# A decoder trunk's last stage: y's third quarter turned by TensorE, PSUM pieces made first, sums of squares folded on GpSimd

### What is the reference?

```python
def rmsnorm(x, g):
    y = xf * lax.rsqrt(jnp.mean(xf * xf, axis=-1, keepdims=True) + EPS)
    return (y * g.astype(jnp.float32)).astype(x.dtype)

def layernorm(x, g, b):
    xc = xf - jnp.mean(xf, axis=-1, keepdims=True)
    var = jnp.mean(xc * xc, axis=-1, keepdims=True)
    return (xc * lax.rsqrt(var + EPS) * g + b).astype(x.dtype)

def ffn(h, w_up, w_down):
    a = jax.nn.relu(h @ w_up)
    return (a * a) @ w_down

for i in range(DEPTH):
    ...
    xp = xp + rmsnorm(op, g_mix_post[i])
    xp = xp + rmsnorm(ffn(rmsnorm(xp, g_ffn_pre[i]), w_ffn_up[i], w_ffn_down[i]), g_ffn_post[i])
```

### Which lines change?

- GpSimd adds the second half of each finished sum to the first (`fold`), and TensorE's statistics multiply that half alone, waiting for `sums_ready`.
- VectorE turns the first two quarters of `y` over blocks 3 to 6, one step per weight quarter, and no longer the third. TensorE turns the third quarter's prompt tokens behind the last product: one group of four transposes ahead of the tail's statistics and one behind them, then the fourth quarter's. The third quarter's samples stay with VectorE.
- The pieces that come from PSUM are made first. VectorE makes all nine; ScalarE's and GpSimd's piece is gone.

```diff
-        Y_BANK = (4, 5, 6)
+        Y_BANK = {(0, 2): 4, (1, 2): 5, (0, 3): 6, (1, 3): 1, (2, 3): 2}
+        Y_TURNS = tuple(Y_BANK)
...
-        PIECES = ((0, 0, CHUNK // 2), (0, CHUNK // 2, CHUNK // 2), (1, 0, CHUNK), (0, CHUNK, CHUNK), (1, CHUNK, CHUNK),
-                  (0, 2 * CHUNK, CHUNK), (0, 3 * CHUNK, CHUNK), (1, 3 * CHUNK, CHUNK))
-        POOL_PIECE = (1, 2 * CHUNK, CHUNK)
+        PIECES = ((0, 2 * CHUNK, CHUNK // 2), (0, 2 * CHUNK + CHUNK // 2, CHUNK // 2), (1, 2 * CHUNK, CHUNK),
+                  (0, 3 * CHUNK, CHUNK), (1, 3 * CHUNK, CHUNK), (0, 0, CHUNK), (1, 0, CHUNK), (0, CHUNK, CHUNK),
+                  (1, CHUNK, CHUNK))
...
+            def fold(acc):
+
+                pool.tensor_tensor(acc[:, 0, :], acc[:, 0, :], acc[:, 1, :], ALU.add).then_inc(sums_ready, 1)
...
+                    if s == s0 + count - 1:
+                        pool.wait_ge(sq_used, s + 1)
+                        fold(acc)
...
+            pool.wait_ge(v_summed, PAIRS)
+            fold(acc_post)
...
-            t, c0, width = POOL_PIECE
             pool.wait_ge(x_tok_ready, 9)
-            pool.wait_ge(y_scaled, 1)
-            pool.tensor_tensor(out_tok[:, t, c0:c0 + width], out_tok[:, t, c0:c0 + width], y_tok[:, t, c0:c0 + width],
-                               ALU.add).then_inc(piece_ready_p, 1)
...
-                        if b in (3, 5):
-                            if q == 0:
+                        if b >= 3:
+                            c = (b - 3) // 2
+                            if q == 0 and b % 2:
                                 dve.wait_ge(gained, 3 * PAIRS + b - 1)
-                            turn_y_prompt(b // 2 - 1, 2 * q)
-                            turn_y_prompt(b // 2 - 1, 2 * q + 1)
-                    if b in (3, 5):
-                        turn_y_samples(b // 2 - 1)
+                            turn_y_prompt(c, NQ * ((b - 3) % 2) + q)
+                    if b in (4, 6):
+                        turn_y_samples(b // 2 - 2)
                 dve.wait_ge(gained, 3 * PAIRS + 6)
-                for b in range(2 * NQ):
-                    turn_y_prompt(2, b)
                 turn_y_samples(2)
...
-                for j in range(2):
-                    mm = pe.matmul(ps_stat, mean_w[:, :], acc[:, j, :], start=(j == 0), stop=(j == 1 and k is None))
+                mm = pe.matmul(ps_stat, mean_w[:, :], acc[:, 0, :], start=True, stop=(k is None))
...
-                        pe.wait_ge(v_summed, PAIRS)
+                        pe.wait_ge(sums_ready, ST_MEAN + 1)
                         statistic(acc_post)
...
-                pe.wait_ge(sq_used, MIX_POST[3][0] + TAIL)
-                token_statistic((acc_post[:, 0, :], acc_post[:, 1, :]), ps[:, 7, 3:6])
+                pe.wait_ge(sums_ready, ST_POST3 + 1)
+                token_statistic((acc_post[:, 0, :],), ps[:, 7, 3:6])
                 last_quarter(N_END - 1, ahi, alo)
+                pe.wait_ge(gained, 3 * PAIRS + 6)
+                turn_y(*Y_TURNS[0])
                 pe.wait_ge(tail_ready, 7)
                 pe.wait_ge(taken, N_END - 1)
                 token_statistic((sq_tail[:, 0, :],), ps[:, 0, 0:3])
                 pe.wait_ge(tail_ready, 8)
                 token_statistic((sq_tail[:, 1, :],), ps[:, 7, 6:9])
+                turn_y(*Y_TURNS[1])
                 pe.wait_ge(gained, 4 * PAIRS)
-                for t in range(3):
-                    for k in range(4):
-                        mm = pe.transpose(ps[:, Y_BANK[t], P * k:P * k + P], y[:, 12 + k, TOK[t]:TOK[t] + P],
-                                          ident[:, :])
-                    mm.then_inc(y_turned, 1)
+                pe.wait_ge(taken, N_END)
+                for t, c in Y_TURNS[2:]:
+                    turn_y(t, c)
+
+            def turn_y(t, c):
+
+                for k in range(4):
+                    mm = pe.transpose(ps[:, Y_BANK[t, c], P * k:P * k + P], y[:, 4 * c + k, TOK[t]:TOK[t] + P],
+                                      ident[:, :])
+                mm.then_inc(y_turned, 1)
```

More of the change, by code:

```diff
@@ L188, in build @@
         out_samp = part(QT * D, CHUNK)
-        y_tok = part(QT * D + CHUNK, QT, 3 * CHUNK)
-        y_samp = part(QT * D + CHUNK + QT * 3 * CHUNK, CHUNK)
-        Y_BANK = (4, 5, 6)
+        y_tok = part(QT * D + CHUNK, QT, 2 * CHUNK)
+        y_samp = part(QT * D + CHUNK + QT * 2 * CHUNK, CHUNK)
+        Y_BANK = {(0, 2): 4, (1, 2): 5, (0, 3): 6, (1, 3): 1, (2, 3): 2}
+        Y_TURNS = tuple(Y_BANK)
         pre_tok, var_tok, sum_tok, root_tok, factor_tok = (
@@ L236, in build @@
         tail_ready = sem("tail_ready")
+        sums_ready = sem("sums_ready")
         stat_ready = sem("stat_ready")
@@ L321, in build @@
         out_ready_v = sem("out_ready_v")
-        piece_ready_p = sem("piece_ready_p")
         samp_ready_p = sem("samp_ready_p")
@@ L468, in _ @@
                 sp.dma_start(io["y_prompt"][0, t * P:(t + 1) * P, cols], out_tok[:, t, cols]).then_inc(stored, 16)
-            sp.wait_ge(stored, 16 * (len(PIECES) + 1 + 4))
+            sp.wait_ge(stored, 16 * (len(PIECES) + 4))
         @block.gpsimd
@@ L572, in _ @@
             residual(3)
-            t, c0, width = POOL_PIECE
             pool.wait_ge(x_tok_ready, 9)
-            pool.wait_ge(y_scaled, 1)
-            pool.tensor_tensor(out_tok[:, t, c0:c0 + width], out_tok[:, t, c0:c0 + width], y_tok[:, t, c0:c0 + width],
-                               ALU.add).then_inc(piece_ready_p, 1)
-            pool.wait_ge(y_scaled, 3)
+            pool.wait_ge(y_scaled, 2)
             pool.tensor_tensor(out_samp[:, :], out_samp[:, :], y_samp[:, :], ALU.add).then_inc(samp_ready_p, 1)
@@ L986, in _ @@
             ffn(1, N_FFN[1], True)
-            t, c0, width = POOL_PIECE
             act.wait_ge(y_tok_ready, 3)
             act.wait_ge(factor_ready, 1)
-            act.activation(y_tok[:, t, c0:c0 + width], y_tok[:, t, c0:c0 + width], ACT.Copy,
-                           scale=factor_tok[:, t:t + 1]).then_inc(y_scaled, 1)
             for c in range(3):
@@ L998, in _ @@
                            ).then_inc(y_scaled, 1)
-            act.wait_ge(y_turned, 3)
-            act.activation(y_samp[3 * SUB:, :], ps[3 * SUB:, Y_BANK[2], :], ACT.Copy, scale=factor_tok[3 * SUB:, 2:3]
+            act.wait_ge(y_turned, len(Y_TURNS))
+            act.activation(y_samp[3 * SUB:, :], ps[3 * SUB:, Y_BANK[2, 3], :], ACT.Copy, scale=factor_tok[3 * SUB:, 2:3]
                            ).then_inc(y_scaled, 1)
-            act.wait_ge(piece_ready_p, 1)
-            act.dma_start(io["y_prompt"][0, t * P:(t + 1) * P, c0:c0 + width], out_tok[:, t, c0:c0 + width]
-                          ).then_inc(stored, 16)
             act.wait_ge(samp_ready_p, 1)
@@ L1541, in _ @@
                 cols = slice(c0, c0 + width)
-                src = y_tok[:, t, cols] if c0 < 3 * CHUNK else ps[:, Y_BANK[t], :]
-                if c0 == 3 * CHUNK:
-                    dve.wait_ge(y_turned, t + 1)
+                c, off = divmod(c0, CHUNK)
+                if c < 2:
+                    src = y_tok[:, t, cols]
+                else:
+                    src = ps[:, Y_BANK[t, c], off:off + width]
+                    dve.wait_ge(y_turned, Y_TURNS.index((t, c)) + 1)
                 dve.scalar_tensor_tensor(out=out_tok[:, t, cols], in0=src, scalar=factor_tok[:, t:t + 1],
@@ L1663, in even_task @@
                 if (n, q) == (1, 0):
-                    pe.wait_ge(sq_used, SQ_X0 + PAIRS)
+                    pe.wait_ge(sums_ready, ST_X0 + 1)
                     pe.wait_ge(g_ready, 2)
@@ L1807, in post_statistic @@
             def post_statistic(k):
-                pe.wait_ge(sq_used, MIX_POST[k][0] + TAIL)
+                pe.wait_ge(sums_ready, MIX_POST[k][1] + 1)
                 statistic(acc_post, k)
@@ L1851, in ffn @@
                 product(base, hhi, hlo, None)
-                pe.wait_ge(sq_used, PRE[2 * l + 1][0] + PAIRS)
+                pe.wait_ge(sums_ready, PRE[2 * l + 1][1] + 1)
                 if l == 0:
@@ L1861, in ffn @@
                 else:
-                    token_statistic((acc_pre[:, 0, :], acc_pre[:, 1, :]), ps[:, 7, 0:3])
+                    token_statistic((acc_pre[:, 0, :],), ps[:, 7, 0:3])
                     product(base + UNIT, ahi, alo, hidden(FG - 1), UNIT // 2 - 1)
@@ L1906, in _ @@
                     if (par, q) == (0, 3):
-                        pe.wait_ge(sq_used, PRE[2][0] + PAIRS)
+                        pe.wait_ge(sums_ready, ST_PRE2 + 1)
                         statistic(acc_pre)
@@ L1936, in _ @@
                     if (b, q) == (0, 0):
-                        pe.wait_ge(v_summed, PAIRS)
+                        pe.wait_ge(sums_ready, ST_MEAN + 1)
                         statistic(acc_post)
                     if (b, q) == (1, 3):
-                        pe.wait_ge(sq_used, SQ_LN + PAIRS)
+                        pe.wait_ge(sums_ready, ST_LN + 1)
                         statistic(acc_pre)
```

### What did one profiled run look like?

The page is one execution under the profiler, slowest core; times in us unless marked ns, Lnnn a source line. Parts: engine busy times, 40 slices in busy tenths (PEclk is TensorE's granted clock), DMA queues, the critical chain, the costliest instruction groups (busy, mean ns, idle before and its releaser), DMA issues.

```text
span 2182.6 us, 43031 instructions
## 1 busy us (share of the span) xinstructions
PE 2150.6 (99%) x17709; PEld 2129.7 (98%) x17709; DVE 1284.5 (59%) x1484; ACT 985.7 (45%) x1230; POOL 197.7 (9%) x153
## 2 busy tenths in 40 slices
PE   7999999999999999999999999999999999999997
PEld 6999999999999999999999999999999999999997
DVE  6566756654554455455576675575455445546778
ACT  5545544543443344344454564454344334434442
POOL 3001211000000000011213201200000000000012
PEclk9999999999999999999999999999999999999998
DMA  7753454656565755555545555555556565556552
GB/s 222 230 191 129 153 182 144 192 176 188 177 187 179 221 182 182 183 179 186 176 147 180 175 164 183 171 159 180 185 179 187 176 189 175 188 176 187 179 171 81
DMA packets 380787, 386.91 MB, mean 177 GB/s; under 512 B 6820, under 2 KB 378588, under 8 KB 380574
## 3 DMA queue, kind: packets, MB, share of 16 engines
q1 hardware_dynamic: 374466, 379.69, 55.8%
q10 hardware_dynamic: 6244, 6.13, 0.9%
HBM read 380.10 MB, written 5.71 MB: 177 GB/s over the span
## 4 chain that ended last, share of the span: by engine, by line
PE 91%; DVE 7%; ACT 1%; issue 0%; DMA 0%; POOL 0%; DVEq 0%; SPq 0%; ACTq 0%; POOLq 0%
PE ps L1562 29%; PE ps L1564 29%; PE ps L1563 29%; DVE region L1305 1%; DVE wlo L1027 1%; DVE hlo L1063 1%; DVE wlo L1035 1%; DVE x L1092 1%; DVE y L1087 0%; ACT whi L607 0%; PE ps L1929 0%; PE ps L1780 0%; PE ps L1766 0%; DVE region L1545 0%; DMA region<-in_x_prompt_dram 0%
## 5 line engine op out<-in xcount | busy, mean ns | idle before, releaser
L1027 DVE TENSOR_TENSOR wlo<-raw,whi 128x1024 fp32r<-128x1024 f32 x688 | 863.9, 1261 | 714.8 <-ACT whi L607 713.8
L607 ACT ACTIVATE whi<-raw 128x1024 fp32r<-128x1024 f32 x688 | 727.1, 1059 | 1008.4 <-PE ps L1564 1001.3
L1562 PE MATMUL ps<-hhi,whi 128*128 128x264 f32 x2944 | 842.3, 286 | 5.5 <-DVE hlo L1063 3.7
L1563 PE MATMUL ps<-hlo,whi 128*128 128x264 f32 x2944 | 834.9, 284 | 0.0
L1564 PE MATMUL ps<-hhi,wlo 128*128 128x264 f32 x2944 | 834.9, 284 | 0.0
L1562 PE MATMUL ps<-ahi,whi 128*128 128x264 f32 x2552 | 723.9, 284 | 0.0
L1563 PE MATMUL ps<-alo,whi 128*128 128x264 f32 x2552 | 722.2, 283 | 0.0
L1564 PE MATMUL ps<-ahi,wlo 128*128 128x264 f32 x2552 | 722.2, 283 | 0.0
L1562 PEld LDWEIGHTS ps<-hhi,whi 128*128 128x128 f32 x2944 | 555.3, 189 | 12.2 <-issue 6.4
L1564 PEld LDWEIGHTS ps<-hhi,wlo 128*128 128x128 f32 x2944 | 555.2, 189 | 0.0
L1563 PEld LDWEIGHTS ps<-hlo,whi 128*128 128x128 f32 x2944 | 555.0, 189 | 0.1
(11 more groups left out here) (231 smaller groups left out, 1046.8 us busy)
## 6 DMA issues: line engine op xcount, KB each, us to landing
raw<-in_w_ffn_up_dram SPq DMA_DIRECT2D x128, 1024.0 KB, 5.6
raw<-in_w_ffn_down_dram SPq DMA_DIRECT2D x128, 1024.0 KB, 5.3
raw<-in_w_in_even_dram SPq DMA_DIRECT2D x36, 1024.0 KB, 5.1
raw<-in_w_in_cmlp_dram SPq DMA_DIRECT2D x32, 1024.0 KB, 5.5
raw<-in_w_out_even_dram SPq DMA_DIRECT2D x16, 1024.0 KB, 5.3
raw<-in_w_out_cmlp_dram SPq DMA_DIRECT2D x16, 1024.0 KB, 5.4
region<-in_x_prompt_dram SPq DMA_DIRECT2D x4, 512.0 KB, 8.0
out_y_prompt_dram<-region SPq DMA_DIRECT2D x6, 256.0 KB
```

The costliest lines, as they stand in the source:

```text
L607: act.activation(whi[:, QK * q:QK * q + QK, :], raw[:, 2 * par + q // 2, k, :], ACT.Copy).then_inc(w_hi_ready, 1)
L1027: dve.tensor_tensor(wlo[:, QK * q:QK * q + QK, :], raw[:, 2 * par + q // 2, k, :], whi[:, QK * q:QK * q + QK, :].bitcast(F32), ALU.subtrac ...
L1562: pe.matmul(out, whi[:, k, cols], hi[:, k, ::-1], start=(k == 0), stop=False)
L1563: pe.matmul(out, whi[:, k, cols], lo[:, k, ::-1], start=False, stop=False)
```

### How long did it take before?

| | |
|---|---|
| median of 3 runs | 2184.05 us (2183.37 to 2185.49) |
| the profiled execution, its own time | 2184.45 us |
| its span in the profile | 2182.6 us |
| TensorE matmuls busy | 2150.6 us (99%) |
| VectorE busy | 1284.5 us (59%) |
| ScalarE busy | 985.7 us (45%) |
| GpSimd busy | 197.7 us (9%) |
| chain that ended last | PE 91%, DVE 7%, ACT 1% |

### Did it help?

About level: a run takes 0.2% less time than it did.

The changed kernel took 2179.35 us (median of 13 runs, 2178.22 to 2181.37) against 2184.18 us before (13 runs): a ratio of 0.998 with a 95% interval of 0.9972 to 0.9988, so 4.8 us, by the interval 2.6 to 6.1 us. Its profiled execution took 2181.3 us, its span 2179.6 us. Of the 13 runs eight took 2178.22 to 2179.38 us at a mean granted clock of 0.998 and five, the profiled one among them, 2180.75 to 2181.37 us at 0.996 to 0.997.

The account below looks back on a forecast made before the run. TensorE was taken to carry the kernel, with VectorE setting its end. End 3.9, statistics 1.3, token statistics 1.3, less 0.9 lost, sum to 5.6 us: 2184.05 - 5.6 = 2178.5 us, between 2175.5 and 2181.5 in 8 of 10 cases.

Parts of the forecast that it names:

- 1.7 us net from the fold: Statistics nobody waits for save 1.3 us, two token statistics 1.3 us; the mean's and the next lose 0.9 us.
- VectorE's turns held the end: Behind the product: VectorE still turns y's third quarter, takes the last half at 2167.34 us; TensorE stands still 3.00 us.
- The end's size: Behind the last product: factors, and the final pieces with them, come forward by 3.9 us.
- The sequence: Tail: one transpose group (0.45 us), six passes (0.65), six more (0.65) end about 1.8 us behind the product, not 5.7.
- The clock's part: Tail's twelve statistic passes: 2.72 us at granted clock 0.75 after TensorE's pause, against about 1.2 us before the pause.
- The pieces would stay near 6.9 us: Final pieces: VectorE gets one more, GpSimd's competing addition is gone, so their time stays near 6.9 us.
- Three statistics with a folded sum: Full-width statistics nobody waits for: each drops two of four passes, 0.44 us; three save 1.3 us.
- those behind a product: Full-width statistics behind a product wait for the tail anyway and save nothing.
- The fold at the layer norm: The mean's statistic and the next lose about 0.9 us each to the addition, gain 0.44: 0.9 us lost.
- the two token statistics: Two token statistics drop six passes each of 0.11 us: 1.3 us saved.
- The sum: Whole kernel: 3.9 + 1.3 + 1.3 - 0.9 = 5.6 us saved, from 2184.05 to 2178.5 us.

### Why was the prediction right, and where its terms were off?

**The main cause of the 4.8 us is the freed end of the kernel.** The forecast was 2178.5 us (2175.5 to 2181.5), from 3.9 us gained at the end and 1.7 us net from the fold; 2179.35 us came. With the new end alone, without the fold, the kernel took 2180.44 us, 4.0 us less than the 2184.45 of the kernel before beside it; with the fold alone it took 2183.97 us, a difference that the interval can't tell from zero.

**VectorE's turns held the end: right.** It ran 36 transposes for 11.38 us until after the product had ended, and took the last half of the last block only at 2167.68 us, 2.4 us late. (The 2167.34 us that the prediction gives for it is the start of the first half.) With twelve of them left there (3.81 us), VectorE waits for TensorE instead, 1.48 and 0.95 us ahead of the two halves, and takes the first at 2165.38 us, while the product still runs.

**The end's size: 3.9 us was foreseen for the first piece, and it came 3.91 us sooner behind the product (6.93 to 3.02 us): right.** The sequence was right too: a group of four transposes and twelve statistic passes were to end about 1.8 us behind the product, and ended 1.81 us behind it (2168.53 against 2166.72 us).

**The clock's part: right in kind.** The twelve passes of the tail took 2.72 us before, at a mean granted clock of 0.75, which lies between the two levels of 0.50 (1.2 GHz) and 1.00 (2.4 GHz), after TensorE had paused for 3.00 us; they took 1.53 us after, at 1.00, without the pause. Filling the pause of the kernel before with 24 idle matmuls brought them to 1.50 us and the first piece 1.2 us forward. The clock is thus about a third of the 3.9 us, VectorE's lateness and the order of work the rest.

**The pieces would stay near 6.9 us: off by 0.8 us, to the good.** They took 6.08 us. The prediction counted one addition of GpSimd beside them, and gone; there were two, and one stayed. The pieces' lengths show where the time went: a piece is 739 ns when nothing competes, the longest was 1755 ns before, with two additions of GpSimd beside the pieces, and 1328 ns after, with one. Both long lengths before (1.75 and 1.74 us) belong to pieces that ran beside one of the additions. That the competition did it is argued from these lengths, not tested. The stores give 0.25 us back (3.53 us from the last piece to the end before, 3.78 after).

**Three statistics with a folded sum, which TensorE doesn't wait for: right.** Each was to drop two of four passes, 1.3 us in all. The changed kernel gained 0.46, 0.45 and 0.32 us on the kernel before across them, 1.23 us; those behind a product gave nothing, as foreseen.

**The fold at the layer norm: right in sign, a little small, and split wrongly.** A loss of 0.9 us was forecast, 1.12 came; with these two folds taken out the kernel took 2178.3 us and the loss was gone from its trace. The prediction put about 0.46 us on each of the two, an addition of 0.9 us less the 0.44 us saved. By TensorE's own matmuls behind each, the mean cost 0.38 us and the variance 0.74 us: their folds took 0.74 and 1.61 us. TensorE was already waiting for GpSimd there (0.7 us ahead of the mean's statistic, 0.3 us ahead of the variance's weights), so the addition lands on the critical path, and it isn't always short. The folds in the changed kernel (ns min/median/max):

```profile
L491 POOL TENSOR_TENSOR acc_pre<-acc_pre x5: 753/1611/1737, 35.2 to 2066.8; 128x264 f32<-128x264 f32 x5
L491 POOL TENSOR_TENSOR acc_post<-acc_post x5: 742/755/761, 355.9 to 2158.5; 128x264 f32<-128x264 f32 x5
```

The variance's fold and what VectorE did beside it, in the timeline:

```profile
1239.95 3.51 DVE L1027 TENSOR_TENSOR wlo<-raw,whi 128x1024 fp32r<-128x1024 f32 x2 [2.20 <-ACT whi L613]
...
1240.77 1.61 POOL L491 TENSOR_TENSOR acc_pre<-acc_pre 128x264 f32<-128x264 f32 x1
```

All three slow folds (1.61, 1.61, 1.74 us) began while VectorE was at such a subtraction of two SBUF operands, and the 0.75 us one at 2158.53 us lies beside VectorE's turns. The Trainium skill, page "GPSIMD Engine Reference", section "Key points", says that GpSimd shares its SBUF interfaces with VectorE and contends with VectorE instructions of two SBUF inputs; these lengths agree. But such a neighbour doesn't slow every fold: those at 1014.13 and 1219.22 us, which had begun 0.4 and 0.5 us ahead of a subtraction, took 0.75 and 0.74 us (and the subtractions 1.45 and 1.35 us instead of 1.23), and the one at 35.23 us, beside a VectorE instruction of two SBUF operands, took 0.82 us.

**The step that failed: the two token statistics were to give 0.65 us each, and the first, that of the last feed-forward's norm, gave nothing.** TensorE's six passes fewer ended in front of a weight quarter that wasn't ready. TensorE's waits from 2066 to 2090 us in the changed kernel:

```profile
PE ps L1563 <- DVE wlo L1027: 0.4, 1, 0.4
```

VectorE's timeline there:

```profile
2075.38 7.94 DVE L1305 STREAM_TRANSPOSE region<-x 32x512 f32<-32x512 f32 x20
...
2083.75 3.50 DVE L1027 TENSOR_TENSOR wlo<-raw,whi 128x1024 fp32r<-128x1024 f32 x3
```

In the kernel before there is no wait in that stretch. VectorE turns x for 7.94 us and only then cuts the quarter, so TensorE, done sooner, waits. Twelve passes had just filled the time. The other token statistic did give its 0.67 us to the product's end, but only because the new end lets it through: with the fold alone TensorE's pause merely grew from 3.00 to 3.66 us.

**The sum.** From the product's end to the end of the kernel it is 12.88 us instead of 17.33, 4.45 us less; the fold gives 1.23 + 0.67 - 1.12 = 0.78 us. That is 5.2 us by the traces against 5.6 forecast; the runs say 4.8 us (2.6 to 6.1).

### What carries over to other kernels?

When the busiest engine has run dry near the end, look for the engine that is still tidying up: work that it can hand to the one that has gone idle pays twice, by its own length and by keeping TensorE's clock up. A pass saved on TensorE counts only where no other engine's result is due right behind it; read the next wait before adding it to the sum. An addition on another engine that saves TensorE a pass belongs where the sum lies ready long before, and not where TensorE already waits for that engine (here 1.1 us for two).

### What did the runs show that was not expected?

TensorE's granted clock fell in the first layer while the engine was busy in every microsecond of the record. In all six profiled kernels it had just issued 32 matmuls of 8 columns each. TensorE's timeline of the kernel before, and of the one with 24 idle matmuls behind the last product:

```profile
171.18 3.64 PE L1732 MATMUL ps<-region 128*128 128x8 f32 x32
...
171.63 3.64 PE L1732 MATMUL ps<-region 128*128 128x8 f32 x32
```

The stretch from 175 to 180 us has 0.68 (before), 0.66 (the fold alone), 0.50 (the changed kernel, the new end alone, and the one without the fold at the layer norm) and 1.00 (the one with the idle matmuls, which change nothing up to there). So the narrow matmuls alone don't decide it. The kernel that has 1.00 here had lost its clock earlier: 0.66 from 25 to 30 us, where the five others have 1.00. What decides where the clock falls stays open.

GpSimd's addition at 188 us follows the clock: across this stretch the lag against the kernel before grows by 1.6 us in each of the kernels with 0.50 and shrinks by 1.55 us in the one with 1.00. So two profiles can lie 3 us apart, two thirds of what the change is worth, by one short stretch that the change doesn't touch. Two single profiles can't be compared by their spans; they can be by landmarks.
